# A hybrid encoder layer on one core: the norm's steps in another order, and the out-projection as Strassen's seven products

## What was changed

In the norm, VectorE adds the squares first and runs `b_part`, the scan and `y_rg` after that; the taps of the width-4 convolution move behind the scaling, and the first two low weight parts come one step earlier. ScalarE takes the last square before the Silu of `gc`, and the root after it.

The out-projection splits `w_out` (by input half and output half) and the input (`y_cv` and `y_r`, by token half of 528) into 2 x 2 blocks and forms seven products instead of eight. A step is one output tile of one product: 8 input tiles, two chunks of 264 tokens, three matmuls each. GpSimd forms the sums of weight blocks and most sums of operands, from a ring of five staged blocks; ScalarE and VectorE split them; VectorE adds the products into `c_out`. The loop is written out, and `yr` is loaded in two halves.

```diff
-SQ_SLOT = [0, 1, 2, 3, 1, 4, 3, 2]
+SQ_SLOT = [0, 1, 2, 3, 1, 4, 3, 4]
 SQ_POOL = [(0, 1, 2), (2, 3, 4), (0, 2, 4)]
-SQ_DVE = [(1, 4, 6), (3, 2, 8), (1, 3, 8), (0, 1, 8)]
+SQ_DVE = [(1, 4, 6), (3, 4, 8), (1, 3, 8), (0, 1, 8)]
...
+PRODUCTS = [((0, 0), ALU.add, (0, 1)), ((0, 1), ALU.subtract, (1, 1)), ((1, 1), None, None),
+            ((0, 0), ALU.add, (1, 1)), ((1, 0), ALU.add, (1, 1)), ((0, 0), None, None),
+            ((1, 0), ALU.subtract, (0, 0))]
+HT = KT // 2
+STEPS = len(PRODUCTS) * HT
+TH = TO // 2
+TC = TH // 2
+N_STAGE = 5
...
+    def b_of(p, k):
+        if p == 1:
+            return c_half(HT + k // 2, k % 2)
+        return [y_r(k, 1), None, y_r(k, 0), y_r(k, 0), y_cv(k, 0), y_r(k, 1), y_cv(k, 1)][p]
+    def b_hi(p, k):
+        return (act_hi, act_lo)[p % 2][:, k, 0:TH]
+    def b_lo(p, k):
+        return (act_hi, act_lo)[p % 2][:, k, TH:2 * TH]
...
+            def load_out(i):
+                s, second, (m, h) = BLOCKS[i]
+                if i < N_STAGE:
+                    if i < 2:
+                        sp.wait_ge(late_los, LATE_PW + 7 + i)
+                    elif i < 4:
+                        sp.wait_ge(pw, 6)
+                    else:
+                        sp.wait_ge(st_out, 16 * 6)
+                else:
+                    u, was_second, _ = BLOCKS[i - N_STAGE]
+                    if was_second:
+                        sp.wait_ge(wo_added, weight_sums(u))
+                    else:
+                        sp.wait_ge(late_los, LATE_OUT + u + 1)
+                e = m * HT + s % HT
+                sp.dma_start(OUT_STAGE[i % N_STAGE], w_out_v[:, (1 - h) * KT:(2 - h) * KT, e * P:(e + 1) * P])\
+                    .then_inc(wo_loaded[i % N_STAGE], 16)
...
+            load_out(0)
+            load_silu(0)
+            load_out(1)
             spill_y(KT - 1)
             sp.wait_ge(yr_out, 16 * KT)
             sp.wait_ge(h_saved, 2 * KT)
-            sp.dma_start(yr[:, :, :], yr_spill.rearrange("k p t -> p k t")).then_inc(yr_in, 16)
...
+            load_yr(1)
+            load_silu(1)
+            load_out(2)
+            load_out(3)
+            load_yr(0)
...
+            def weight_sum(s):
+                i, op = FIRST_BLOCK[s], PRODUCTS[s // HT][1]
+                if op is not None:
+                    for b in (i, i + 1):
+                        pool.wait_ge(wo_loaded[b % N_STAGE], 16 * (b // N_STAGE + 1))
+                    TT(OUT_STAGE[i % N_STAGE], OUT_STAGE[i % N_STAGE], OUT_STAGE[(i + 1) % N_STAGE], op)\
+                        .then_inc(wo_added, 1)
+            def operand_sum(p, k):
+                if p == 1:
+                    if k % 2 == 1:
+                        return
+                    if k == 0:
+                        pool.wait_ge(yr_in[0], 16)
+                        pool.wait_ge(yr_in[1], 16)
+                        pool.wait_ge(pw, KT)
+                        pool.wait_ge(yc, KT)
+                        pool.wait_ge(st_out, 16 * 6)
+                    TT(b_of(1, k), y_r(k, 0), y_r(k, 1), ALU.add).then_inc(b_sum, 1)
+                elif p == 2:
+                    if k % 2 == 0:
+                        pool.wait_ge(b_sum, k // 2 + 1)
+                    else:
+                        pool.wait_ge(b_sum_v, k // 2 + 1)
+                    TT(b_of(2, k), y_r(k, 0), y_cv(k, 0), ALU.subtract).then_inc(b_sum, 1)
+                elif p == 3:
+                    pool.wait_ge(b_low, 2 * KT + k + 1)
+                    TT(b_of(3, k), y_cv(k, 0), y_r(k, 1), ALU.add).then_inc(b_sum, 1)
+                elif p == 5:
+                    pool.wait_ge(b_sum, b_sums(3) + k + 1)
+                    TT(b_of(5, k), y_cv(k, 1), y_r(k, 1), ALU.subtract).then_inc(b_sum, 1)
+                elif p == 6:
+                    pool.wait_ge(b_sum, b_sums(5) + k + 1)
+                    TT(b_of(6, k), y_cv(k, 0), y_cv(k, 1), ALU.add).then_inc(b_sum, 1)
+            weight_sum(0)
...
+            weight_sum(1)
+            for s in range(STEPS):
+                if s + 2 < STEPS:
+                    weight_sum(s + 2)
+                for k in (2 * (s % HT), 2 * (s % HT) + 1):
+                    operand_sum(s // HT + 1, k)
...
+            def step_product(s, k, c0, n, bank):
+                buf = (act_hi, act_lo)[s // HT % 2]
+                return product(ps[:, bank, 0:n], WHI[s % 2][:, k], WLO[s % 2][:, k], buf[:, k, c0:c0 + n],
+                               buf[:, k, TH + c0:TH + c0 + n], k == 0, k == KT - 1)
...
+            def turn_half(s):
+                p, f = s // HT, s - FINAL
+                e, h = s % HT + (p in (4, 6)) * HT, p // 5
+                pe.wait_ge(o_scaled, f + 1)
+                if f == 0:
+                    pe.wait_ge(yc, KT)
+                else:
+                    pe.wait_ge(o_placed, f)
+                row = c_half(e, h)
+                for i in range(4):
+                    pe.transpose(ps[:, 4, i * P:(i + 1) * P], row[:, i * P:(i + 1) * P], ident[:, :])
+                pe.transpose(ps[0:16, 5, 0:P], row[:, 4 * P:TH], ident[:, :]).then_inc(o_turned, 1)
...
+            for s in range(PAIRED):
+                p, ei = divmod(s, HT)
+                pe.wait_ge(late_los, LATE_OUT + s + 1)
+                bank_free(s)
                 for k in range(KT):
+                    if ei == 0:
+                        pe.wait_ge(b_low, p * KT + k + 1)
+                    for j in range(2):
+                        mm = step_product(s, k, j * TC, TC, 2 * (s % 2) + j)
+                    if ei == HT - 1 and k < KT - 1:
+                        mm.then_inc(b_used, 1)
+                    if k == 2 and s == 5 * HT + 1:
+                        pe.wait_ge(o_ssq, KT)
+                        sums(0, ssq[0], True, True)
+                    if k == 5 and s > FINAL:
+                        turn_half(s - 1)
+                mm.then_inc(oproj, 1)
...
-            for j in range(2):
-                turn_out(0, j, True)
-            o_tile(1, True)
-            with pe.Fori(2, KT - 1) as e:
-                o_tile(e, False)
-            last_o_tile()
...
+            pe.wait_ge(late_los, LATE_OUT + PAIRED + 1)
+            pe.wait_ge(o_ssq, PAIRED - 2 - FINAL + 1)
+            last_chunk(PAIRED, *CHUNK_A, 0, {5: lambda: turn_half(PAIRED - 1)})
+            pe.wait_ge(late_los, LATE_OUT + PAIRED + 2)
+            pe.wait_ge(o_ssq, PAIRED - 1 - FINAL + 1)
+            last_chunk(PAIRED + 1, *CHUNK_A, 2, {5: turn_6a})
+            last_chunk(PAIRED, *CHUNK_B, 1, {2: sums_6a, 5: sums_turn_7a})
+            last_chunk(PAIRED + 1, *CHUNK_B, 3, {4: turn_6b, 6: sums_6b})
+            pe.wait_ge(last_set, 1)
+            turn_tiles(2, o_last, 5)
+            pe.wait_ge(last_sqd, 2)
+            sums(2, last_sq[2], False, True)
...
-            for k in range(3, KT - 1):
+            for k in range(3, KT):
                 centred_square(k)
-            root(c - 1)
             act.preload_act_table(ACT.Silu)
             act.wait_ge(proj, n + 8)
             act.wait_ge(sgc_out, 16 * c)
             silu_pair(silu_gc[:, 0:2 * OCH], LAST_BANK["gc"][0], gc_read)
-            centred_square(KT - 1)
+            root(c - 1)
             act.wait_ge(w_loaded[0], 16 * 21)
             w_hi_part(0, 0)
+            act.wait_ge(w_loaded[1], 16 * 21)
             act.wait_ge(proj, n + 9)
-            silu_chunk(silu_gc[:, 2 * OCH:TO], LAST_BANK["gc"][2], gc_read)
-            act.wait_ge(w_loaded[1], 16 * 21)
             w_hi_part(1, 1)
...
+            def out_high(s):
+                i = FIRST_BLOCK[s]
+                if PRODUCTS[s // HT][1] is None:
+                    act.wait_ge(wo_loaded[i % N_STAGE], 16 * (i // N_STAGE + 1))
                 else:
+                    act.wait_ge(wo_added, weight_sums(s))
+                if s < 2:
+                    act.wait_ge(pw, KT - 1 + s)
+                else:
+                    act.wait_ge(oproj, s - 1)
+                A(WHI[s % 2], OUT_STAGE[i % N_STAGE], ACT.Copy).then_inc(w_his, 1)
+            def operand_high(p, k):
+                if p < 2:
+                    if k < KT - 1:
+                        act.wait_ge(v_used, k + 1)
+                    else:
+                        act.wait_ge(pw, KT)
+                elif k < KT - 1:
+                    act.wait_ge(b_used, (p - 2) * (KT - 1) + k + 1)
+                else:
+                    act.wait_ge(oproj, (p - 1) * HT)
+                if p == 1:
+                    act.wait_ge((b_sum, b_sum_v)[k % 2], k // 2 + 1)
+                elif p in (2, 3, 5, 6):
+                    act.wait_ge(b_sum, b_sums(p) + k + 1)
+                A(b_hi(p, k), b_of(p, k), ACT.Copy).then_inc(b_high, 1)
+            def next_operand_high(s):
+                p, i = divmod(s + 1, HT)
+                if p + 1 < len(PRODUCTS):
+                    for k in (2 * i, 2 * i + 1):
+                        operand_high(p + 1, k)
...
+            for s in range(PAIRED):
+                p, ei = divmod(s, HT)
+                out_high(s + 2)
```

(280 more changed lines are left out.)

316 lines of the change are left out of this document (107 added, 209 removed).

## What the kernel has to compute

```python
xn = rms_norm(x, pre_g)
u = einsum('btd,de->bte', xn, w_in)                  # w_in: 1024 x 5120
xr, gr, cv_v, cv_g, gc = split(u, 5)
xr = causal_dwconv(xr, rg_cw, width 4) + rg_cb
y_r = rg_lru(xr) * silu(gr)                          # gates, then a scan over time
v = causal_dwconv(cv_v * sigmoid(cv_g), width 31) + cv_cb
v = silu(layer_norm(v, cv_lg, cv_lb))
y_c = (v @ cv_w2 + cv_b2) * silu(gc)                 # cv_w2: 1024 x 1024
y = concat([y_r, y_c]) @ w_out                       # w_out: 2048 x 1024
return x + rms_norm(y, post_g), states               # meta tokens are dropped from y
```

## Where the time went without the edit

| | before |
|---|---|
| three runs, us | 823.0, 823.29, 824.45; median 823.29 |
| profiled execution, us | 823.27; span in the trace 821.5 |
| TensorE, mean granted clock | 0.995 |
| busy in the span, us | matmul 802.6, weight load 782.4, VectorE 565.4, ScalarE 374.5, GpSimd 265.4 |
| busy from 640 to 700 us (out-projection) | matmul 59.76, weight load 59.03, VectorE 15.28, ScalarE 12.52, GpSimd 0.00 |
| busy from 480 to 520 us (norm) | matmul 36.78, VectorE 32.57, ScalarE 34.42, GpSimd 10.03 |
| one 128x1024 weight block, ns | high part on ScalarE 1054, low part on VectorE 1262, low part on GpSimd 2450 |
| 128x416 of an output chunk, ns | scale on ScalarE 608, square 510, add to the sum of squares on VectorE 588 |

### Its profile

The page is one execution under the profiler, slowest core; times in us unless marked ns, Lnnn a source line. Parts: engine busy times, 40 slices in busy tenths (PEclk is TensorE's granted clock), DMA queues, the critical chain, the costliest instruction groups (busy, mean ns, idle before and its releaser), DMA issues.

```text
span 821.5 us, 12193 instructions
## 1 busy us (share of the span) xinstructions
PE 802.6 (98%) x4964; PEld 782.4 (95%) x4964; DVE 565.4 (69%) x507; ACT 374.5 (46%) x571; POOL 265.4 (32%) x159
## 2 busy tenths in 40 slices
PE   6999999999999999999999999899999999999996
PEld 4899999999999999999999998899999999999996
DVE  6589999999989959959959987952529222212225
ACT  6622483483482482482482588932427212221221
POOL 5325446446446546546547722010110000000000
PEclk9999999999999999999999999999999999999998
DMA  8311112112212202202202210433191111111047
GB/s 275 83 53 52 58 46 79 65 40 64 87 30 77 77 26 77 79 24 77 81 23 77 77 52 1 158 104 102 33 331 47 52 51 52 39 38 51 26 148 274
DMA packets 78737, 65.44 MB, mean 80 GB/s; under 512 B 2587, under 2 KB 71835, under 8 KB 78706
## 3 DMA queue, kind: packets, MB, share of 16 engines
q1 hardware_dynamic: 77776, 63.91, 24.2%
q0 software_dynamic: 928, 1.12, 0.5%
q10 hardware_dynamic: 2, 0.00, 0.0%
HBM read 51.77 MB, written 13.25 MB: 79 GB/s over the span
## 4 chain that ended last, share of the span: by engine, by line
PE 91%; DVE 5%; ACT 1%; DMA 1%; issue 1%; SPq 0%; POOL 0%; DVEq 0%; ACTq 0%
PE ps L745 29%; PE ps L746 29%; PE ps L747 29%; PE ps L778 2%; DMA x_in<-in_x_prompt 1%; PE ps L989 1%; DVE conv_out L1768 1%; DVE x_norm L1574 1%; DVE rg_x L1675 0%; DVE sqs L1779 0%; DVE act_lo L1583 0%; DVE conv_out L1788 0%; PE ps L769 0%; DVE rb L1686 0%; ACT sq_junk L1089 0%
## 5 line engine op out<-in xcount | busy, mean ns | idle before, releaser
L745 PE MATMUL ps<-act_hi,w_hi 128*128 128x352 f32 (+5 forms) x1320 | 433.0, 328 | 1.7 <-DVE act_lo L1583 1.3
L747 PE MATMUL ps<-act_hi,w_lo 128*128 128x352 f32 (+5 forms) x1320 | 427.5, 324 | 0.0
L746 PE MATMUL ps<-act_lo,w_hi 128*128 128x352 f32 (+2 forms) x1128 | 365.6, 324 | 0.0
L1643 DVE SCALAR_TENSOR_TENSOR ps<-cv_in,par_cv,ps 128x1086 f32<-128x1086 f32 x232 | 313.9, 1353 | 7.8
L745 PEld LDWEIGHTS ps<-act_hi,w_hi 128*128 128x128 f32 x1320 | 248.2, 188 | 8.2 <-issue 7.0
L747 PEld LDWEIGHTS ps<-act_hi,w_lo 128*128 128x128 f32 x1320 | 248.2, 188 | 0.1
L746 PEld LDWEIGHTS ps<-act_lo,w_hi 128*128 128x128 f32 x1128 | 212.1, 188 | 0.2
L594 POOL TENSOR_TENSOR w_lo<-wstage,w_hi 128x1024 fp32r<-128x1024 f32 x40 | 97.4, 2450 | 75.6 <-ACT w_hi L1078 75.5
L1078 ACT ACTIVATE w_hi<-wstage 128x1024 fp32r<-128x1024 f32 x63 | 65.7, 1054 | 101.4 <-PE ps L747 89.6
L1563 DVE TENSOR_TENSOR w_lo<-wstage,w_hi 128x1024 fp32r<-128x1024 f32 x24 | 30.3, 1262 | 60.6 <-ACT w_hi L1078 60.6
L745 PE MATMUL ps<-act_lo,w_hi 128*128 128x416 f32 (+2 forms) x192 | 63.4, 330 | 0.0
(11 more groups left out here) (197 smaller groups left out, 813.6 us busy)
## 6 DMA issues: line engine op xcount, KB each, us to landing
wstage<-in_w_in SPq DMA_DIRECT2D x40, 512.0 KB, 3.9
wstage<-in_w_out SPq DMA_DIRECT2D x16, 512.0 KB, 3.6
silu_spill<-silu_gc SPq DMA_DIRECT2D x8, 528.0 KB, 2.7
yr_spill<-y_rg SPq DMA_DIRECT2D x8, 528.0 KB, 2.8
silu_l<-silu_spill SPq DMA_DIRECT2D x8, 528.0 KB, 4.0
yr<-yr_spill SPq DMA_DIRECT2D x1, 4224.0 KB, 14.5
wstage<-in_cv_w_pw SPq DMA_DIRECT2D x8, 512.0 KB, 4.8
x_in<-in_x_prompt SPq DMA_DIRECT2D x7, 512.0 KB, 6.3
```

What stands on the lines that cost most here:

```text
L745: pe.matmul(out, wh, xh, start=start, stop=False)
L746: pe.matmul(out, wh, xl, start=False, stop=False)
L747: return pe.matmul(out, wl, xh, start=False, stop=stop)
L1643: STT(out=acc, in0=src, scalar=w, in1=acc, op0=ALU.mult, op1=ALU.add).then_inc(taps, 1)
```

## Timing with the edit

New time over old: 0.9862, so faster.

The changed kernel takes 811.88 us (median of four runs, 810.39 to 813.3) against 823.14 us before: a ratio of 0.9862, 95% interval 0.9843 to 0.9881, or 11.3 us less. The execution profiled after took 810.39 us, with a span of 808.5 us against 821.5 us.

The account below looks back on a forecast made before the run. The prediction took TensorE's matmul pitch to bound the out-projection: 823.3 us before, minus 21 (matmuls), minus 2 (norm), plus 4 (new start, tail, late helpers) gives about 804.5 us, range 799 to 813 us.

Parts of the forecast that it names:

- The matmuls: Out-projection on TensorE: 0.1215 us per 264-column matmul, 1,344 in 163 us; with transposes 172 us against 193, 21 us less.
- The norm: Norm stage: VectorE adds squares before the scan and splits first weights before the first product, so 2 us gained.
- The new start: Start of the out-projection: half of yr must be loaded, split and summed first, 1 us lost.
- the tail: End of the kernel: four residual halves as before, but one more block to finish on VectorE, 1 us lost.
- the helpers come late: Out-projection steps of 5.8 us, with GpSimd's sums at 5.0 us: some steps get their operands late, 2 us lost.
- The rival forecast for a slower kernel: Out-projection: every step waits 1 us for GpSimd's sums and the split behind them, 28 us; slower was given 0.07.

## Review

### Why the prediction was right in direction and short on one term

- **The time.** 811.88 us lies inside the forecast range of 799 to 813 us, and the kernel is faster as forecast, but 7.4 us slower than the likeliest time of 804.5 us (the forecast's own terms add up to 804.3). That the range held was partly luck: one term was too small by 8.5 us, and two others came out better than counted, by 1.6 and 1 us.
- **The matmuls: right in price.** The forecast was 0.1215 us for a matmul of 264 columns, from a line between 256 and 416 columns. It measured 0.1217 us, so 1,344 take about 164 us. When VectorE's subtractions took their second input from PSUM and GpSimd's sums were kept, 177.3 us passed from the start of the out-projection's first matmul to the start of its last, against 197.1 us in the kernel before (616.78 to 813.90 us). That is the gain of seven products in place of eight, 19.8 us; 21 us were forecast. The two lengths, forecast as 172 and 193 us, were both 4 to 5 us too short, and in their difference this nearly cancels.
- **The norm: right in mechanism, too small.** 2 us were counted for squares added before the scan and weights split earlier. With the norm's order changed alone the kernel took 819.51 us against 823.13 us: 3.6 us. TensorE's two waits there, 1.6 and 1.7 us, are gone whole.
- **The new start and the tail.** 1 us was counted for a start of the out-projection that needs half of `yr` loaded, split and summed first; it cost nothing. From the pointwise projection's first matmul to the out-projection's it took 72.9 us, the same as with the norm's order changed alone. For the tail 1 us was counted too: from the start of the last matmul to the end it is 9.15 us after and 7.6 us before, 1.6 us more.
- **The step that failed: the helpers come late, 2 us.** It measured about 10.5 us. The forecast filled a step of 5.8 us with durations of VectorE and of GpSimd that each has when it runs alone (VectorE "4 to 5 us"), and feared only GpSimd's own 5.0 us. But a subtraction of VectorE with both inputs in SBUF is held while GpSimd runs a two-input sum: for 528 columns 0.70 us becomes up to 2.9 us, for a weight block 1.22 us becomes up to 2.8 us. VectorE was busy for 149.3 us of the out-projection's 187.9 us, instead of 106.6 us with the sums cut to 16 columns.
- **The main cause of the measured time.** The kernel is faster because seven products replace eight (19.8 us of TensorE's time) and because TensorE no longer waits in the norm (3.6 us). It is not faster still because of this hold. With nothing changed but the second input of these subtractions, taken from PSUM, the kernel took 801.41 us instead of 811.88 us, about 10.5 us less, and TensorE's waits for split weights fell from 6.3 us to 0.9 us.
- **The waits are paid twice.** After the stop of 3.5 us TensorE's granted clock fell to 0.66 of full speed in the mean from 629 to 633 us, and the matmuls started 0.22 us apart, near twice 0.122 us; after the stop of 2.27 us that ended at 655.40 us it was 0.74 from 657 to 661 us. By these starts the two slow stretches cost an estimated 3.2 us. The out-projection took 187.9 us, against 177.6 us with the second input from PSUM: 5.4 us of that difference are waits for split weights, 3.2 us the clock, and 1.0 us waits for ScalarE's scaled tiles; the rest, under 1 us, stays open. With the sums out of the way the clock stayed at 1.00. A budget of waits that counts only idle time misses this part.
- **The order of GpSimd's queue** is a smaller, second cause. With the operand sums put ahead of the weight sum the kernel took 807.16 us, 4.7 us less, but the longest wait grew to 4.0 us. This and the 10.5 us are not to be added: both shorten the same waits.
- **The rival forecast for a slower kernel** (a microsecond of wait in every step, 28 us, given as about 829 us; by the forecast's other terms it would be 830) did not come. The waits for split weights are three, all in the first seven steps.

The Trainium skill's page "SBUF — State Buffer", section "Who interferes with whom", says that a VectorE instruction with two SBUF inputs contends with a GpSimd instruction that reads SBUF, and that one with at most one SBUF input, outside the modes that use two ports, does not. The traces agree: 0.70 us against up to 2.9 us for the first kind; 23 additions and subtractions of 528 columns with one input in PSUM that ran wholly under such sums took 0.69 to 0.71 us. The same section of the Trainium skill calls the lock exclusive, and the traces agree: whichever engine starts second waits for the other. GpSimd's weight sum at 693.67 us started 0.03 us after a subtraction of VectorE and took 3.46 us instead of 2.40, while that subtraction kept its 1.23 us; VectorE's next subtraction then started under the sum and took 2.90 us.

### What to carry to other kernels

When work is moved to GpSimd beside a VectorE that subtracts or adds two SBUF tiles, budget both with their durations under each other, not alone; a wait that ends on VectorE may be GpSimd's doing. Here the profile before showed it already, in the tap of the width-4 convolution, which has two SBUF inputs (busy us, mean ns, idle before):

```profile
L1675 DVE SCALAR_TENSOR_TENSOR rg_x<-rg_in,par_rg,rg_x 128x1080 f32<-128x1080 f32 x21 | 39.4, 1875 | 0.9 <-ACT rg_x L1197 0.4
```

It averaged 1,875 ns over the whole span, but took 1.34 to 1.35 us from 508 us on, where GpSimd was idle, and 3.53 us at 210.51 us, where a weight part of GpSimd of 2.40 us started with it. Such a spread at one shape is the sign to look for. Give VectorE inputs from PSUM where one is at hand, or put GpSimd's sums where VectorE has no such work.

### What the runs showed of the hardware that was not expected

The hold is a wait for the whole sum, not a sharing of speed. Of the 84 subtractions that split weights and operands in the changed kernel, 44 took over 0.1 us longer than alone. Each of these ended 0.56 to 0.57 us (528 columns) or 1.08 to 1.09 us (1,024 columns) after the sum of GpSimd during which it had started. So an instruction of 0.70 us became up to 2.9 us, and how long it takes hangs on how much of the sum is left when it starts. GpSimd was slowed as well (112.1 us busy against 87.9 us for the same 54 instructions).

And the clock did not fall as TensorE stopped but after it had resumed: 1.4 us after the stop of 3.5 us (627.07 us to 628.45 us), and 0.2 us after the stop of 2.27 us (655.40 us to 655.63 us). The matmuls were back at full pace from 631.75 us and from 659.10 us.
